# Last layer of a three-layer kernel: the local keys' projection moves ahead of the second half of the queries, and the compression's two halves go around the branch gates

## The chip, the cores and the metric

The kernel runs as one program on one NeuronCore of one Trainium2 chip. The metric is the device time of one execution in microseconds (us). Five engines run beside each other, each in its own program order, and meet at semaphores: TensorE (PE, with its weight loads shown apart as PEld), VectorE (DVE), ScalarE (ACT), GpSimd (POOL) and SyncE (SP), which here only issues transfers.

## The reference, cut to what matters

Two layers of a transformer (a neighbourhood attention, then a grouped-query attention) come first; they are not touched. The third layer works on 512 tokens of width 1024, and this is the part whose beginning the change reorders:

```
def hybrid_layer(x, norm_g, w_in, ...):
    h = rms_norm_2(x, norm_g)
    proj = h @ w_in
    (q, kc, vc, ks, vs, kw, vw, gl, g_nsa, rwkv_in, g_rwkv) = _split(proj, IN_SIZES)
    o_nsa = nsa_mixer(q, kc, vc, ks, vs, kw, vw, gl, cmp_pos_k, cmp_w1_k, cmp_w2_k, ...)
    o_nsa = o_nsa * jax.nn.silu(g_nsa)
    ...
def compress_blocks(kv, pos_emb, w1, w2):
    ch = kv.reshape(B, G, S // 16, 16, D)
    blk = jnp.concatenate([ch[:, :, :-1], ch[:, :, 1:]], axis=3) + pos_emb
    return jax.nn.silu(blk.reshape(B, G, -1, 32 * D) @ w1) @ w2
def nsa_mixer(...):
    k_cmp = compress_blocks(kc, pos_k, w1_k, w2_k)      # and v_cmp of vc
    p_cmp = masked_softmax(q @ k_cmp * SCALE, ...)      # compressed branch
    # block_fn, per 128 queries: selected branch (ks, vs) and local, windowed branch (kw, vw)
    g = jax.nn.sigmoid(gate_logits)                     # three gates a head, one per branch
    o = g[0] * o_cmp + g[1] * o_sel + g[2] * o_win
```

With 512 tokens every block is selected and the window holds all of them, so the kernel computes both the selected and the local branch as causal attention over all keys.

## The kernel before, in words

A projection with split numbers is done as three matmuls: each float32 operand is a rounded high part and the rest (low part), and high x high, high x low and low x high are summed in one PSUM bank. The weights come in pieces ("halves", 1 MB each where 256 columns wide, 0.5 MB where 128) through a ring in SBUF: four raw slots and two slots for high parts. For each piece, in the order in which `load` names them:

- SP (L2742) issues the piece's load, once the last user on PE of the piece four places earlier is done (`half_last[n - NRAW]`, set by `used3`, counted by the semaphore `filled`). SP issues strictly in this order.
- ACT copies it to the high slot (`high`, L1359), once it has landed and the split piece two before is used.
- POOL subtracts in four quarters, which leaves the low part in the raw slot (`lower`, L2607).
- PE waits for the low part (`need3`), or for its quarters (`gate_c`).

The weights of the compression's first layer (W1K and W1V, each in two pieces of 1 MB) are loaded through the same four slots but used in plain float32, so they need neither ACT nor POOL. `need` only waits for the landing.

PE writes into eight banks in turn. `begin` waits until the bank's tenant of eight keys ago has been emptied by ACT or DVE, `end` counts up `filled`, and `take` on the other side waits for that.

The order at the start of the last layer is written out by hand on each engine. On PE it was: Ckv (keys and values to be compressed), Csel (selected branch), Cq 0 and Cq 1 (queries, two halves), Cwin (local keys and values), each of the last four as four tiles of 24 matmuls; then Cbg (branch gates, key `bg`, one bank, 24 matmuls of 512 columns); then the compression's first layer `hid`, 32 matmuls a half, with the four small transposes of the gates (`bgT`, L854) between the halves; then the transposes of queries and keys (`qp`, `qr`, `kz`, L867 and L871, three banks for each of four token tiles); `hidT` (L876); and the output gate `gate_c(0)` (key `og`, weights Cog 0), which is followed by the compression's second layer (`kcmp`, `vcmp`), `gate_c(1)`, the compressed scores and so on.

ACT empties `sel`, `q0`, `q1` and `win` in that order, takes the tanh of the gates (L1649), empties `bgT`, takes the tanh of `hid` (L1653), and empties `qp`, `qr`, `kz`; the high part of Cog 0 is made ahead of token tile 2. DVE scales the gates (L2201), rotates queries and keys (L2213 to L2219), and finishes the gates and `hid` (L2222, L2225).

Of the kernel before, what the change touches and what calls it, by code (L numbers as in the profile page):

```python
# [33 lines left out]
P = 128  # L34
# [72 lines left out]
def program(nc, A, out):  # L107
    ctx = ExitStack()
    with ctx:
# [105 lines left out]

        for name, a, b in (("Ckv", 512, 768), ("Csel", 768, 1024), (("Cq", 0), 0, 256), (("Cq", 1), 256, 512),
                           ("Cwin", 1024, 1280), ("Cbg", 1280, 1408)):
            load(name, cols(w_in2, a, b), (KB, b - a))
        for n in range(2):
            for name, w in (("W1K", A["cmp_w1_k_2"][0]), ("W1V", A["cmp_w1_v_2"][0])):  # L220
                load((name, n), w[1024 * n:1024 * n + 1024].rearrange("(k p) n -> p k n", p=P), (8, 256), False)
        for n in range(2):
# [231 lines left out]
        def _(pe):  # L454
# [44 lines left out]
            def used3(name):  # L499
                half_last[HI[name]] = len(J) - 1  # L500
# [332 lines left out]
            tokens("Csel", "sel")  # L833
            tokens(("Cq", 0), "q0")
            tokens(("Cq", 1), "q1")
            tokens("Cwin", "win")
            need3("Cbg")
            fm3("bg", "v", "Cbg", 0, act2)
            used3("Cbg")


            pe.wait_ge(S("C_flat"), 2)
            b = begin("hid", "v", apart=True)
            for ii in range(16):
                for n, name in enumerate(("W1K", "W1V")):
                    if ii % 8 == 0:
                        need((name, ii // 8))
                    ins = mm(b[64 * n:64 * n + 64, 0:256], fl[:, n, ii * 64:ii * 64 + 64], W((name, ii // 8))[:, ii % 8, :],
                             ii == 0, ii == 15)
                if ii == 7:  # L850
                    pe.wait_ge(S("bg_tanh"), 1)
                    bt = begin("bgT", "a")
                    for i in range(NT):
                        turned_gates = nc.tensor.transpose(bt[:, i * 24:i * 24 + 24], thC[0:24, 0, i * P:(i + 1) * P],  # L854
                                                           ident[0:24, 0:24])
                    end(turned_gates)
# [6 lines left out]
            for i in range(NT):  # L863
                for name, src in (("qp", q2), ("qr", q2r)):
# [453 lines left out]
        def _(act):  # L1318
# [318 lines left out]
            for n in range(2):  # L1637
                high(HI[("Cq", n)] + 1)
# [11 lines left out]
            b = take(act, "bgT")  # L1650
            give(copy(gt[:, :, :], b[:, 0:96].rearrange("p (i n) -> p i n", i=NT)), "bgT")
# [172 lines left out]
        def _(dve):  # L1824
# [374 lines left out]

            b = take(dve, "bg")  # L2200
            give(TT(thC[0:24, 0, :], b[0:24, :], srow[0:24, :], ALU.mult), "bg")  # L2201
            evacuated(dve, ("win", NT - 1))
            for n, (src, dst) in enumerate(((q2, q2r), (kd, kd))):
# [16 lines left out]
                dve.wait_ge(S("C_rope"), 2 * n + 2)  # L2220
            evacuated(dve, "bgT")
            link(TS(gt[:, :, :], gt[:, :, :], 0.5, 0.5, ALU.mult, ALU.add))  # L2222
            b = take(dve, "hid")
            dve.wait_ge(S("C_thh"), 1)
            give(STT(hid_t, thh, 1.0, b[:, 0:256], ALU.add, ALU.mult), "hid")  # L2225
            scaled(("og", 0), Gn[:, 0, :])
            dve.wait_ge(S("C_clear"), 3)
# [362 lines left out]
        def _(pool):  # L2590
# [125 lines left out]
            nc.gpsimd.memset(kz[:, :, :, :, :], 0.0).then_inc(S("C_clear"), 1)  # L2716
            lower(HI[("Cq", 1)], HI[("Cog", 1)])
            pool.wait_ge(S("N_probs"), 4 * NSTEP)
# [12 lines left out]
        def _(sp):  # L2731
# [3 lines left out]
            for n, (src, (k, m)) in enumerate(halves):  # L2735
# [6 lines left out]
                sp.dma_start(dst, src).then_inc(raw_loaded[n % NRAW], 16)  # L2742
                if n == HI[("Cq", 1)]:
                    for i in range(NT):
# [44 lines left out]
```

## Time and profile before

| | us |
|---|---|
| three runs | 1226.94, 1227.66 (median), 1229.54 |
| the profiled execution | 1229.92 |
| its span, first to last instruction | 1228.1 |
| PE busy in it | 1140.7 (93%) |
| mean granted clock of PE | 0.984 |

The profiled execution is one more run, 2.26 us above the median. Its span leaves out 1.8 us around the first and last instruction. "Busy" is the time in which an engine had an instruction under way; a matmul's own duration is longer than its share of a stream, since matmuls overlap, so stretches are read from starts. The part that the change touches lies between 743 and 842 us of the span.

### The profile page before, as it was taken

The page shows a single profiled execution, that of the slowest core. Times are in us where ns is not written, and L with a number is a line of the kernel's source. Part 1 is how long each engine was busy: PE and PEld are TensorE (multiplying, and loading weights), DVE is VectorE, ACT ScalarE, POOL GpSimd, SP SyncE. Part 2 cuts the span into 40 slices and gives each one's busy share as a digit, 9 for nine tenths or more (in the row PEclk, how much of TensorE's full clock was granted, in tenths as well). Part 3 has the DMA queues.
Part 4 walks back from the last instruction along what each step waited for, and adds up shares of the span by engine and source line. Part 5 has one row for each costly group of instructions (what it writes and reads, how often), then busy time and mean ns, then how long its engine had stood idle before and what let it go on. Part 6 is the DMA issues. An engine that isn't in the chain of part 4 may idle for free.

```text
span 1228.1 us, 24858 instructions
## 1 busy us (share of the span) xinstructions
PE 1140.7 (93%) x10339; PEld 956.0 (78%) x10339; DVE 603.1 (49%) x1379; ACT 513.5 (42%) x1039; POOL 435.2 (35%) x375
## 2 busy tenths in 40 slices
PE   3999999999898999899998994988999999999995
PEld 3988887889898998665798994966777787678862
DVE  5000002841728257788417344027884897335547
ACT  4232224952424432688623353342884431233321
POOL 5744484884445435301345334330006341000000
PEclk9999999999999999999999997999999999999999
DMA  7433243323121222200231225262002232100001
GB/s 212 143 104 97 77 135 103 81 61 104 45 94 48 91 94 78 69 1 1 70 103 36 70 69 128 73 185 69 2 1 70 69 94 92 55 23 3 4 2 69
DMA packets 74394, 89.87 MB, mean 73 GB/s; under 512 B 3073, under 2 KB 67722, under 8 KB 74154
## 3 DMA queue, kind: packets, MB, share of 16 engines
q1 hardware_dynamic: 70136, 78.65, 20.4%
q0 software_dynamic: 2416, 8.26, 2.7%
q10 hardware_dynamic: 1730, 1.38, 0.6%
q8 instruction: 82, 1.34, 0.4%
q14 instruction: 30, 0.25, 0.1%
HBM read 84.01 MB, written 4.26 MB: 72 GB/s over the span
## 4 chain that ended last, share of the span: by engine, by line
PE 75%; DVE 11%; ACT 6%; issue 3%; POOL 2%; DMA 2%; ACTq 1%; DVEq 0%; POOLq 0%
PE bank L477 70%; PE bank L769 2%; ACT arena L1330 2%; POOL ring_parts L2607 1%; DVE stat L1856 1%; DVE stat L1857 1%; DVE arena L1875 1%; ACT ring_parts L1359 1%; PE bank L679 1%; PE bank L953 1%; DVE arena L1867 1%; ACT arena L1446 1%; DMA token_scales<-stat 1%; ACT arena L1709 1%; ACT arena L1339 1%
## 5 line engine op out<-in xcount | busy, mean ns | idle before, releaser
L2607 POOL TENSOR_TENSOR ring_parts<-ring,ring_parts 128x512 fp32r<-128x512 f32 (+1 forms) x236 | 310.6, 1349 | 421.7 <-ACT ring_parts L1359 330.2
L477 PE MATMUL bank<-ring_parts,hT_parts 128*128 128x256 f32 x1536 | 310.1, 285 | 8.4 <-ACT hT_parts L1364 3.6
L477 PE MATMUL bank<-ring_parts,arena_parts 128*128 128x256 f32 x1344 | 291.9, 286 | 21.1 <-POOL ring_parts L2607 16.4
L477 PEld LDWEIGHTS bank<-ring_parts,hT_parts 128*128 128x128 f32 x1536 | 247.6, 192 | 10.4 <-POOL ring_parts L2607 3.7
L477 PEld LDWEIGHTS bank<-ring_parts,arena_parts 128*128 128x128 f32 x1344 | 225.4, 192 | 23.3 <-POOL ring_parts L2607 16.7
L477 PE MATMUL bank<-hT_parts,ring_parts 128*128 128x512 f32 x692 | 231.2, 394 | 0.0
L477 PE MATMUL bank<-arena_parts,ring_parts 128*128 128x512 f32 x652 | 226.4, 399 | 2.8 <-POOL ring_parts L2607 2.8
L1330 ACT ACTIVATE arena<-bank 128x512 f32<-128x512 f32 (+5 forms) x295 | 139.9, 541 | 188.8 <-PE bank L477 184.9
L477 PE MATMUL bank<-arena 64*64 64x64 f32 (+7 forms) x2288 | 176.8, 300 | 7.7 <-ACT arena L1709 2.9
L477 PEld LDWEIGHTS bank<-arena 128*64 128x64 f32 (+3 forms) x2288 | 119.2, 144 | 52.8 <-issue 18.9
L477 PEld LDWEIGHTS bank<-hT_parts,ring_parts 128*128 128x128 f32 x692 | 130.6, 189 | 30.7
L477 PEld LDWEIGHTS bank<-arena_parts,ring_parts 128*128 128x128 f32 x652 | 123.8, 190 | 32.1 <-ACT arena L1330 3.0
L1359 ACT ACTIVATE ring_parts<-ring 128x2048 fp32r<-128x2048 f32 (+1 forms) x59 | 111.2, 1885 | 59.0 <-PE bank L477 57.5
L1926 DVE SCALAR_TENSOR_TENSOR arena<-arena,bank 128x512 f32<-128x512 f32 x8 | 5.5, 688 | 172.0 <-ACT arena L1434 172.0
L2624 POOL TENSOR_TENSOR hT_parts<-hT,arena_parts 128x512 fp32r<-128x512 f32 x16 | 20.4, 1285 | 89.6 <-ACT arena_parts L1385 89.5
L477 PE MATMUL bank<-ring,arena 64*64 64x64 f32 (+3 forms) x512 | 49.2, 303 | 1.1 <-DMA ring<-in_cmp_w_v 0.8
L2613 POOL TENSOR_TENSOR arena_parts<-arena,hT_parts 128x512 fp32r<-128x512 f32 x26 | 34.5, 1360 | 44.1 <-ACT hT_parts L1364 44.1
L1572 ACT ACTIVATE arena<-bank,stat 128x512 f32<-128x512 f32 x64 | 43.1, 686 | 12.8 <-PE bank L477 6.7
L1993 DVE TENSOR_TENSOR x<-x,bank 128x256 f32<-128x256 f32 x32 | 13.4, 420 | 70.8 <-PE bank L477 70.8
L2123 DVE TENSOR_REDUCE stat<-bank 128x1 f32<-128x512 f32 x64 | 39.7, 682 | 12.9 <-PE bank L477 12.9
L2015 DVE SCALAR_TENSOR_TENSOR arena<-arena,bank 128x256 f32<-128x256 f32 x32 | 13.4, 419 | 60.5 <-PE bank L477 54.8
L1493 ACT ACTIVATE arena<-bank 128x256 f32<-128x256 f32 x32 | 12.2, 382 | 63.7 <-PE bank L477 63.7
(259 smaller groups left out, 1425.1 us busy)
## 6 DMA issues: line engine op xcount, KB each, us to landing
ring<-in_a_w_in SPq DMA_DIRECT2D x16, 1024.0 KB, 5.4
ring<-in_w_in SPq DMA_DIRECT2D x15, 1024.0 KB, 5.5
ring<-in_b_w_in SPq DMA_DIRECT2D x10, 1024.0 KB, 5.1
ring<-in_ple_w_gate SPq DMA_DIRECT2D x8, 1024.0 KB, 5.2
arena<-rpb_rows POOLq DMA_DIRECT2D x16, 256.0 KB, 3.5
ring<-in_a_w_out SPq DMA_DIRECT2D x4, 1024.0 KB, 5.1
ring<-in_b_w_out SPq DMA_DIRECT2D x4, 1024.0 KB, 5.0
ring<-in_w_out SPq DMA_DIRECT2D x4, 1024.0 KB, 5.1
```

The costliest lines, as they stand in the source:

```text
L477: return nc.tensor.matmul(o, l, r, start=start, stop=stop)
L679: ins = nc.tensor.transpose(b[:, o:o + P], pA[:, u % 8, o:o + P], ident)
L769: ins = nc.tensor.transpose(b[:, k * P:(k + 1) * P], pB[u % 8][:, k * P:(k + 1) * P], ident)
L1330: return nc.scalar.activation(o, i, ACT.Copy, scale=scale)
L1359: nc.scalar.activation(rounded(high_slot(n)[:, 0:m]), raw_slot(n)[:, 0:m], ACT.Copy).then_inc(s_whi, 1)
L1572: give(nc.scalar.activation(pB[u % 8], b[:, :], ACT.Exp, bias=stat[:, c:c + 1], accum_out=stat[:, c + 8:c + 9]), key)
L1993: give(TT(xs, xs, b[:, 0:w], ALU.add), key)
L2015: give(STT(tp[:, u % 2, :], thp[:, u % 4, :], 1.0, b[:, 0:256], ALU.add, ALU.mult), key)
L2123: nc.vector.tensor_reduce(stat[:, 128 + u % 8:129 + u % 8], b[:, :], X, ALU.max, negate=True)\
L2607: nc.gpsimd.tensor_tensor(rounded(r), r, read_back(high_slot(n)[:, o:o + m // 4]), ALU.subtract)\
L2613: nc.gpsimd.tensor_tensor(rounded(v), v, read_back(tile_of(hTf, tag, i, hf)), ALU.subtract)\
L2624: nc.gpsimd.tensor_tensor(rounded(hT[:, j, :]), hT[:, j, :], read_back(o_high[:, T * j:T * j + T]), ALU.subtract)\
```

## The change: what it does

1. The pieces' order becomes Ckv, Csel, Cq 0, Cwin, Cq 1, W1K 0, W1V 0, Cbg, W1K 1, W1V 1, Cog 0, Cog 1. Before it was Ckv, Csel, Cq 0, Cq 1, Cwin, Cbg, W1K 0, W1V 0, W1K 1, W1V 1, Cog 0, Cog 1.
2. PE does Cwin ahead of Cq 1, then the first half of `hid`, then `bg`, then the second half of `hid`; `bgT` goes behind the transposes of token tile 0.
3. ACT empties `win` ahead of `q1`, makes the high part of Cog 0 behind `q1` and ahead of the gates' tanh, and empties `bgT` behind token tile 0.
4. DVE rotates first and then scales the gates; it finishes `hid` ahead of the gates.

```diff
-        for name, a, b in (("Ckv", 512, 768), ("Csel", 768, 1024), (("Cq", 0), 0, 256), (("Cq", 1), 256, 512),
-                           ("Cwin", 1024, 1280), ("Cbg", 1280, 1408)):
+        for name, a, b, n in (("Ckv", 512, 768, None), ("Csel", 768, 1024, None), (("Cq", 0), 0, 256, None),
+                              ("Cwin", 1024, 1280, None), (("Cq", 1), 256, 512, 0), ("Cbg", 1280, 1408, 1)):
             load(name, cols(w_in2, a, b), (KB, b - a))
-        for n in range(2):
-            for name, w in (("W1K", ...), ("W1V", ...)):
+            if n is not None:
+                for kv, w in (("W1K", ...), ("W1V", ...)):
...
+            pe.wait_ge(S("C_flat"), 2)
+            hid_bank = begin("hid", "v", apart=True)
+            hidden(0)
             need3("Cbg")
             fm3("bg", "v", "Cbg", 0, act2)
             used3("Cbg")
...
-                if ii == 7:
-                    pe.wait_ge(S("bg_tanh"), 1)
-                    bt = begin("bgT", "a")
...
-                    used3(("W1K", 0))
-                    used3(("W1V", 0))
-            end(ins, "hid")
+            used3(("W1K", 0))
+            used3(("W1V", 0))
+            end(hidden(1), "hid")
             used3(("W1K", 1))
             used3(("W1V", 1))
             pe.wait_ge(S("C_rope"), 4)
             for i in range(NT):
+                if i == 1:
+                    pe.wait_ge(S("bg_tanh"), 1)
+                    bt = begin("bgT", "a")
...
-            high(HI["Cbg"])
-            keys_values(1, "win")
+                if n == 0:
+                    high(HI[("Cq", 1)])
+                    keys_values(1, "win")
+            high(HI[("Cog", 0)])
             evacuated(act, "bg")
...
             for i in range(NT):
-                if i == 2:
-                    high(HI[("Cog", 0)])
+                if i == 1:
+                    b = take(act, "bgT")
```

(`hidden(n)` is the old loop over 16 pairs of matmuls, cut into two halves of eight.)

On PE, from the end of the gates' projection to the first transposes of queries, before (the matmuls `bank<-ring,arena` are `hid`, those of 24 columns `bgT`, `arena_parts` or `hT_parts` on the left is a projection by columns, here `bg`):

```order
L477 MATMUL bank<-arena_parts_52,ring_parts_51 128x512
L477 MATMUL bank<-ring,arena 64x256 [waits raw_loaded0,drained_by_scalar,C_flat]
L477 MATMUL bank<-ring,arena 64x256 [waits raw_loaded1]
L477 MATMUL bank<-ring,arena 64x256 x14
L854 MATMUL bank<-cst,arena 128x24 [waits drained_by_scalar,bg_tanh]
L854 MATMUL bank<-cst,arena 128x24 x3
L477 MATMUL bank<-ring,arena 64x256 [waits raw_loaded2]
L477 MATMUL bank<-ring,arena 64x256 [waits raw_loaded3]
L477 MATMUL bank<-ring,arena 64x256 x14
L867 MATMUL bank<-cst,x 128x128 [waits drained_by_scalar,C_rope]
```

and now:

```order
L477 MATMUL bank<-ring,arena 64x256 [waits raw_loaded3,drained_by_scalar,C_flat]
L477 MATMUL bank<-ring,arena 64x256 [waits raw_loaded0]
L477 MATMUL bank<-ring,arena 64x256 x14
L477 MATMUL bank<-arena_parts_52,ring_parts_51 128x512 [waits drained_by_scalar,weight_low_parts]
...
L477 MATMUL bank<-hT_parts_50,ring_parts_51 128x512
L477 MATMUL bank<-arena_parts_52,ring_parts_51 128x512
L477 MATMUL bank<-ring,arena 64x256 [waits raw_loaded2]
L477 MATMUL bank<-ring,arena 64x256 [waits raw_loaded3]
L477 MATMUL bank<-ring,arena 64x256 x14
L870 MATMUL bank<-cst,x 128x128 [waits drained_by_scalar,C_rope]
```

The gates' 24 matmuls now stand between the two halves of `hid`, where the four transposes stood; nothing stands between the gates and the second half.

On ACT, from the last copy of the third of the projections by tokens on, before (`ring_parts<-ring` is `high`, the 24x512 activation is the gates' tanh, 128x96 empties `bgT`, L1653 or now L1656 is the tanh of `hid`):

```order
L1330 ACTIVATE arena<-bank,stat 128x128
L1649 ACTIVATE arena<-arena 24x512 [waits drained_by_vector]
L1330 ACTIVATE arena<-bank 128x96 [waits filled]
L1653 ACTIVATE arena<-bank 128x256 [waits filled]
L1330 ACTIVATE arena<-bank 128x4x128 [waits filled,C_clear]
L1330 ACTIVATE arena<-bank 128x4x128 [waits filled]
L1330 ACTIVATE arena<-bank 64x4x128 [waits filled]
L1330 ACTIVATE arena<-bank 64x4x128
L1330 ACTIVATE arena<-bank 128x4x128 [waits filled] x2
L1330 ACTIVATE arena<-bank 64x4x128 [waits filled]
L1330 ACTIVATE arena<-bank 64x4x128
L1359 ACTIVATE ring_parts_51<-ring 128x2048 [waits filled,raw_loaded0]
```

and now:

```order
L1333 ACTIVATE x<-bank,stat 128x256
L1362 ACTIVATE ring_parts_51<-ring 128x2048 [waits filled,raw_loaded0]
L1654 ACTIVATE arena<-arena 24x512 [waits drained_by_vector]
L1656 ACTIVATE arena<-bank 128x256 [waits filled]
L1333 ACTIVATE arena<-bank 128x4x128 [waits filled,C_clear]
L1333 ACTIVATE arena<-bank 128x4x128 [waits filled]
L1333 ACTIVATE arena<-bank 64x4x128 [waits filled]
L1333 ACTIVATE arena<-bank 64x4x128
L1333 ACTIVATE arena<-bank 128x96 [waits filled]
L1333 ACTIVATE arena<-bank 128x4x128 [waits filled] x2
```

The high part of Cog 0, which waits for the load into raw slot 0, moved from behind token tile 1 to ahead of the gates' tanh, so the tanh, `hid` and all copies of transposes are queued behind that load.

On SP, from the copy of x to DRAM to the output gate's first load, before:

```order
L2746 DMA x_kept<-x 128x1024 [waits x_fin] x4
L2742 DMA ring<-in_w_in 128x8x256 [waits filled]
L2742 DMA ring<-in_w_in 128x8x128 [waits filled]
L2742 DMA ring<-in_cmp_w_k 128x8x256 [waits filled]
L2742 DMA ring<-in_cmp_w_v 128x8x256 [waits filled]
L2742 DMA ring<-in_cmp_w_k 128x8x256 [waits filled]
L2742 DMA ring<-in_cmp_w_v 128x8x256 [waits filled]
L2742 DMA ring<-in_w_in 128x8x256 [waits filled] x2
```

and now:

```order
L2750 DMA x_kept<-x 128x1024 [waits x_fin] x4
L2746 DMA ring<-in_w_in 128x8x256 [waits filled]
L2746 DMA ring<-in_cmp_w_k 128x8x256 [waits filled]
L2746 DMA ring<-in_cmp_w_v 128x8x256 [waits filled]
L2746 DMA ring<-in_w_in 128x8x128 [waits filled]
L2746 DMA ring<-in_cmp_w_k 128x8x256 [waits filled]
L2746 DMA ring<-in_cmp_w_v 128x8x256 [waits filled]
L2746 DMA ring<-in_w_in 128x8x256 [waits filled] x2
```

The gates' load (128x8x128, 0.5 MB) moved behind the first W1K and W1V; the second W1V is now freed by the end of `bg` in the new place, as the two loads behind it are.

## Rows read from the trace of the kernel before

**Rows 1.** Page, part 1: busy time, share of the span, instructions.

```profile
PE 1140.7 (93%) x10339; PEld 956.0 (78%) x10339; DVE 603.1 (49%) x1379; ACT 513.5 (42%) x1039; POOL 435.2 (35%) x375
```

**Rows 2.** Chain that ended last, 740 to 845 us: start, us, what.

```profile
738.18 9.53 DMA token_scales<-stat
...
753.96 5.95 POOL ring_parts L2607 x4
...
759.96 42.07 PE bank L477 x312
...
819.49 14.89 PE bank L477 x68
```

**Rows 3.** Timeline, PE: start, us, operation, [idle before, releaser].

```profile
796.29 0.40 PE L477 MATMUL bank<-arena_parts,ring_parts 128*128 128x512 f32 x1
```

**Rows 4.** The same view, PE, 801 to 820 us.

```profile
801.94 3.67 PE L477 MATMUL bank<-ring,arena 128*64 128x256 f32 x32
805.54 0.42 PE L854 MATMUL bank<-cst,arena 24*128 24x24 f32 x4
...
807.37 3.67 PE L477 MATMUL bank<-ring,arena 128*64 128x256 f32 x30 [0.83 <-DMA ring<-in_cmp_w_v]
810.97 1.09 PE L867 MATMUL bank<-cst,x 128*128 128x128 f32 x8
...
816.26 0.38 PE L876 MATMUL bank<-cst,arena 128*128 128x128 f32 x2
819.49 0.57 PE L477 MATMUL bank<-arena_parts,ring_parts 128*128 128x512 f32 x1 [2.84 <-POOL ring_parts L2607]
```

**Rows 5.** The same view, PE, around the second output gate.

```profile
826.78 0.45 PE L477 MATMUL bank<-arena,w 128*64 128x64 f32 x4
...
827.72 0.50 PE L477 MATMUL bank<-arena_parts,ring_parts 128*128 128x512 f32 x1
...
833.37 0.44 PE L477 MATMUL bank<-arena 128*128 128x64 f32 x3
```

**Rows 6.** Stretches: busy (x instructions) PE, PEld, DVE, ACT, POOL; clock; DMA share; GB/s.

```profile
760.00:765.00 5.00, 5.00 (x23) 5.00 (x24) 4.34 (x7) 0.00 (x0) 5.00 (x2) 0.50 0.00 0
819.50:823.10 3.60, 3.60 (x9) 2.83 (x10) 0.00 (x0) 3.53 (x9) 3.56 (x3) 0.53 0.02 5
823.10:826.70 3.60, 3.60 (x16) 2.70 (x15) 0.00 (x0) 1.54 (x1) 1.98 (x2) 1.00 0.00 0
```

**Rows 7.** Timeline, SP: issues of both W1V and the output gates.

```profile
785.18 0.37 SPq L2742 DMA_DIRECT2D ring<-in_cmp_w_v  x1
...
802.04 0.37 SPq L2742 DMA_DIRECT2D ring<-in_cmp_w_v  x1
806.00 6.07 SPq L2742 DMA_DIRECT2D ring<-in_w_in  x4
```

**Rows 8.** Line 2742, 802 to 803 us (W1V 1): issue to landing.

```profile
DMA to landing us min/median/max: 5.3/5.3/5.3
```

**Rows 9.** Line 2742, 806.3 to 806.8 us (Cog 0 and Cog 1): issue to landing.

```profile
DMA to landing us min/median/max: 5.5/6.8/8.1
```

**Rows 10.** Timeline, ACT, 796 to 825 us.

```profile
796.50 0.74 ACT L1330 ACTIVATE arena<-bank,stat 128x256 f32<-128x256 f32 x2 [2.10 <-PE bank L477]
802.76 0.63 ACT L1649 ACTIVATE arena<-arena 24x512 f32<-24x512 f32 x1 [5.53 <-DVE arena L2201]
...
811.08 0.38 ACT L1653 ACTIVATE arena<-bank 128x256 f32<-128x256 f32 x1 [4.82 <-PE bank L477]
811.72 4.34 ACT L1330 ACTIVATE arena<-bank 128x512 f32<-128x512 f32 x8 [0.26 <-PE bank L867]
816.09 1.91 ACT L1359 ACTIVATE ring_parts<-ring 128x2048 fp32r<-128x2048 f32 x1
818.03 4.81 ACT L1330 ACTIVATE arena<-bank 128x512 f32<-128x512 f32 x10
```

**Rows 11.** Timeline, POOL, 815 to 830 us.

```profile
818.08 4.98 POOL L2607 TENSOR_TENSOR ring_parts<-ring,ring_parts 128x512 fp32r<-128x512 f32 x4 [28.19 <-ACT ring_parts L1359]
```

More of the change, by code:

```diff
@@ L214, in program @@
         w_in2 = A["w_in_2"][0]
[L216 to L217 removed]
+        for name, a, b, n in (("Ckv", 512, 768, None), ("Csel", 768, 1024, None), (("Cq", 0), 0, 256, None),
+                              ("Cwin", 1024, 1280, None), (("Cq", 1), 256, 512, 0), ("Cbg", 1280, 1408, 1)):
             load(name, cols(w_in2, a, b), (KB, b - a))
[L219 to L221 removed]
+            if n is not None:
+                for kv, w in (("W1K", A["cmp_w1_k_2"][0]), ("W1V", A["cmp_w1_v_2"][0])):
+                    load((kv, n), w[1024 * n:1024 * n + 1024].rearrange("(k p) n -> p k n", p=P), (8, 256), False)
         for n in range(2):
@@ L834, in _, with hidden @@
             tokens(("Cq", 0), "q0")
+            tokens("Cwin", "win")
             tokens(("Cq", 1), "q1")
-            tokens("Cwin", "win")
+            def hidden(n):
+                for ii in range(8 * n, 8 * n + 8):
+                    for m, name in enumerate(("W1K", "W1V")):
+                        if ii % 8 == 0:
+                            need((name, n))
+                        ins = mm(hid_bank[64 * m:64 * m + 64, 0:256], fl[:, m, ii * 64:ii * 64 + 64],
+                                 W((name, n))[:, ii % 8, :], ii == 0, ii == 15)
+                return ins
+            pe.wait_ge(S("C_flat"), 2)
+            hid_bank = begin("hid", "v", apart=True)
+            hidden(0)
             need3("Cbg")
@@ L863, in _ @@
             for i in range(NT):
+                if i == 1:
+                    pe.wait_ge(S("bg_tanh"), 1)
+                    bt = begin("bgT", "a")
+                    for m in range(NT):
+                        turned_gates = nc.tensor.transpose(bt[:, m * 24:m * 24 + 24], thC[0:24, 0, m * P:(m + 1) * P],
+                                                           ident[0:24, 0:24])
+                    end(turned_gates)
                 for name, src in (("qp", q2), ("qr", q2r)):
@@ L1637, in _ @@
             for n in range(2):
-                high(HI[("Cq", n)] + 1)
+                high(HI["Cwin" if n == 0 else "Cbg"])
                 for l in range(2):
@@ L1655, in _ @@
             for i in range(NT):
-                if i == 2:
-                    high(HI[("Cog", 0)])
+                if i == 1:
+                    b = take(act, "bgT")
+                    give(copy(gt[:, :, :], b[:, 0:96].rearrange("p (i n) -> p i n", i=NT)), "bgT")
                 for name, dst in (("qp", qTp), ("qr", qTr)):
@@ L2220, in _ @@
                 dve.wait_ge(S("C_rope"), 2 * n + 2)
-            evacuated(dve, "bgT")
-            link(TS(gt[:, :, :], gt[:, :, :], 0.5, 0.5, ALU.mult, ALU.add))
+            b = take(dve, "bg")
+            give(TT(thC[0:24, 0, :], b[0:24, :], srow[0:24, :], ALU.mult), "bg")
             b = take(dve, "hid")
@@ L2225, in _ @@
             give(STT(hid_t, thh, 1.0, b[:, 0:256], ALU.add, ALU.mult), "hid")
+            evacuated(dve, "bgT")
+            link(TS(gt[:, :, :], gt[:, :, :], 0.5, 0.5, ALU.mult, ALU.add))
             scaled(("og", 0), Gn[:, 0, :])
@@ L2716, in _ @@
             nc.gpsimd.memset(kz[:, :, :, :, :], 0.0).then_inc(S("C_clear"), 1)
-            lower(HI[("Cq", 1)], HI[("Cog", 1)])
+            lower(HI["Cwin"], HI[("Cog", 1)])
             pool.wait_ge(S("N_probs"), 4 * NSTEP)
@@ L2742, in _ @@
                 sp.dma_start(dst, src).then_inc(raw_loaded[n % NRAW], 16)
-                if n == HI[("Cq", 1)]:
+                if n == HI["Cwin"]:
                     for i in range(NT):
```

18 lines of the change are left out of this document (1 added, 17 removed).

## The prediction

> **What bounds the kernel now.** I read the page's first part, then the chain that ended last around the change, then PE, SP, ACT and POOL one by one there. PE is busy 93% of the span [rows 1], so what counts is where PE waits or runs at its slower clock. Two places stand ahead of the output gate. The first, from 738 to 760 us, is the token scales' trip to DRAM and back and then POOL's four quarters of Cq 0 [rows 2]. The change moves nothing ahead of that: Cwin takes Cq 1's place in the list, with the same load, the same high copy and the same four quarters. The second is POOL's first quarter of Cog 0 at 818.08, for which PE stood idle 2.84 us ahead of `gate_c(0)` at 819.49 [rows 4, 11]. A smaller wait, 0.83 us at 807.37, is for the last W1V [rows 4]. Behind 819.49 PE carries the chain for 14.89 us [rows 2], so a delay at that point arrives whole at the compressed scores.
>
> The 2.84 us cost more than themselves. From 819.5 to 823.1 the granted clock was 0.53, the 1.2 GHz level, with 9 matmuls in 3.60 us; in the next 3.60 us it was 1.00, the 2.4 GHz level, with 16 [rows 6]. So `gate_c(0)` and what starts behind it took 826.78 - 819.49 = 7.29 us, and the same 24 matmuls of `gate_c(1)` took 833.37 - 827.72 = 5.65 us [rows 4, 5]. The difference, 1.64 us, is what I take for one short slow stretch.
>
> **The change part by part.**
>
> *Up to the gates.* Cwin and Cq 1 are 96 equal matmuls each, and they only swap. `bg` ran 796.29 to 801.94, 5.65 us [rows 3, 4]; half of `hid` ran 801.94 to 805.54, 3.60 us [rows 4]. The two swap too, so `bg` ends at 796.29 + 3.60 + 5.65 = 805.54 instead of 801.94. The gates' weights are now loaded when Cwin is used up, one projection ahead of `hid`, where SP issued the first W1V before, at 785.2 [rows 7]. With a whole megabyte's 5.3 us [rows 8], a whole high copy of 1.9 us [rows 10] and a whole low part of 5.0 us [rows 11], all too large for half a megabyte, they are ready by 797.2, and PE wants them at 799.9. I cost this at nothing; the cover is 2.7 us. The first W1V is issued a projection earlier and is hidden as well.
>
> *The second W1V.* Its raw slot belonged to the gates, free at 801.94. SP issued it at 802.04, it took 5.3 us [rows 7, 8], and PE covered most of that with half of `hid` (3.60 us) and the gates' transposes (0.35 us), so 0.83 us were left to wait [rows 4]. Now its slot belongs to the first W1K, whose use is counted at the end of `bg`, and the next work on PE is the half of `hid` that needs it. Issued at 805.65, it lands at 810.95, and all but one matmul of the second half wait for it. The wait is 811.0 - 805.6 = 5.4 us in place of 0.83. At full clock the second half (3.60 us) ends at 814.6, against 810.97 before [rows 4]: 3.6 us later.
>
> *The clock behind this wait.* The trace has no 5.4 us wait of PE here. Its nearest rows are the 2.84 us wait with one short slow stretch behind it, 1.64 us, and the long wait ahead of 759.96, behind which the clock was 0.50 for all of 760 to 765 [rows 2, 6], which is more slow time than the second half of `hid` needs: it would run at half rate throughout, 3.60 us more. From below it is nothing. I take the short stretch, since 5.4 is nearer to 2.84 than to 16: the second half ends at 814.6 + 1.64 = 816.2.
>
> The Trainium skill ("TensorE: Matmul & The Clock Gate", section "HAM oscillation — how this bites in real kernels") says that a wait for a transfer lets the gate close, so that what follows starts cold. It speaks against this change, which moves such a wait from 2.84 to 5.4 us; the trace agrees [rows 6]. The page "DMA: Bandwidth & Descriptors" ("Anatomy of one DMA") gives a fixed 2.0 us plus the bytes at 436 GB/s, 4.4 us for 1.05 MB; this trace has 5.3 [rows 8], and the measurement decides. By the page's figure, called an estimate, the wait would be 4.5 us and the end 0.9 us earlier.
>
> *From `hid` to the output gate, on PE.* The transposes took 810.97 to 816.64 (the last starts at 816.26 and lasts 0.38), 5.67 us; the gates' transposes now stand inside and add 0.42 [rows 4]: 6.1 us. That gives 816.2 + 6.1 = 822.3.
>
> *The same on ACT.* ACT now makes the high part of Cog 0 first. The load is issued right behind the second W1V; of the pair in the trace the first landed 5.5 us after its issue and the second 8.1 us [rows 9]. The second one's issue was 0.5 us later, so it landed 3.1 us behind the first. With W1V first at 810.95, Cog 0 lands at 814.1 (before: 811.5). High copy 1.92, gates' tanh 0.63, then `hid`: ACT is free for it at 816.7, in place of 811.08 [rows 10], and everything of ACT is queued behind. From there 0.38 for `hid`, 4.34 for the copies of two tiles, 0.25 for `bgT` [rows 10], the last an estimate of mine, half of one copy of 512 columns (4.81 / 10 = 0.48): the bank that `gate_c(0)` takes over from `kz` of tile 1 is free at 816.7 + 5.0 = 821.7. PE at 822.3 is later, by 0.6 us.
>
> *What is given back.* Cog 0's first quarter is ready at 814.1 + 1.92 + 1.3 = 817.3, so the 2.84 us wait is gone, and with it its slow stretch. `gate_c(0)` then takes 5.65 us: 822.3 + 5.65 = 828.0, against 826.78. That is +1.2 us: 3.6 (wait), 1.6 (clock) and 0.4 (`bgT`) are new, 2.84 and 1.64 are gone, and 0.1 is rounding.
>
> *Behind it.* ACT finishes the copies later: 8 more copies and two small ones, 4.81 us [rows 10], from 821.7 to 826.5, still ahead of 828.0. The high part of Cog 1 is then ready at 828.4 (before 824.65) and its first low quarter at 829.8; `gate_c(2)` starts behind 834, cover 4 us. DVE's new order ends at 817.6 and 819.9, and its next work comes at 828. All of this shifts with PE. So +1.2 us in all: 1229.92 + 1.2 = 1231.1 by the profiled execution, which lies 2.26 us above the median, so 1227.66 + 1.2 = 1228.9.
>
> **The rivals.**
>
> *A. Transfers share, slower.* If W1V no longer goes first but shares the engines with Cog 0 and Cog 1, issued within a microsecond of it, it takes what the second of a pair took, 8.1 us. For it: three whole megabytes are now issued together, where there were two. Against it: the first of the pair in the trace took 5.5 us, hardly above the 5.3 of a lone load [rows 8, 9]. The Trainium skill ("DMA: Bandwidth & Descriptors", "Queues, rings and completion order") says that descriptors are taken in ring order but that completion is not FIFO, which leaves this open. Price: second half of `hid` from 813.8, end 817.4 and with the slow stretch 819.0, gate from 825.1, end 830.8: +4.0, or 1231.7. It decides from a landing 6.6 us after the issue on, where the sum passes 2.5 us.
>
> *B. The clock stays slow for longer, slower.* If the second half runs at half rate throughout, it ends at 818.2; the gate starts at 824.3 and ends at 829.9: +3.2, or 1230.9. For it: the clock behind the long wait [rows 6]. Against: that wait was three times as long.
>
> *C. Better than the sum.* If the wait costs no slow stretch and Cog 0 lands as early as before, ACT is free at 814.3 and PE at 814.6 + 6.1 = 820.7; the gate ends at 826.4: -0.4, or 1227.3. For it: the 0.83 us wait cost no clock. Against: it needs both.
>
> *D. Really faster.* To gain 2.5 us, the gate has to end at 824.3, so the second half of `hid` would have to begin at 809.0, with W1V landing 3.3 us after its issue, and Cog 0 by 811.0. No row has that; the chance only holds what I have not seen.
>
> *E. The move does nothing, because the second W1V isn't late.* Only if its load were issued earlier; the list and the use counted at `bg`'s end exclude it.
>
> **How the numbers follow.** A change of 0.2%, 2.5 us, is about what a measurement of this kernel can tell from none. Chances: my sum 0.58, A 0.13, B 0.13, C 0.12, D 0.03, E 0.01. Within the sum's own range (1227.3 to 1230.6) some 0.05 fall over the bound, so slower is 0.13 x 0.9 + 0.13 x 0.7 + 0.05 = 0.26, faster 0.04 (D and a little of C), and the same 0.70. The range reaches down past C by the runs' own scatter, to 1226.4, and up to A, 1231.9.
>
> **What would show it.** In the new profile: PE idle about 5.4 us ahead of the second half of `hid`, with `in_cmp_w_v` named; a granted clock near half in or behind it; Cog 0's high copy on ACT ahead of the gates' tanh, beginning at about 814; no wait of PE for POOL ahead of `gate_c(0)`, which starts near 822.3 and ends near 828; everything behind shifted by about a microsecond. I am wrong if the wait is under 3 us or over 7, if the Cog 0 copy waits into 816, or if a further wait, in the transposes or ahead of `gate_c(2)`, shows.

## The result and the profile after

| | before | changed |
|---|---|---|
| median of 20 runs, us | 1227.99 | 1231.57 |
| median without the one disturbed run of each | 1227.97 | 1231.02 |
| lowest | 1226.23 | 1228.38 |
| span of the profiled execution | 1228.1 | 1230.7 |
| mean granted clock in it | 0.984 | 0.978 |

The ratio is 1.0025, with a 95% interval of 1.0015 to 1.0035: slower by 3.1 us, between 1.8 and 4.3. A repeat gave 1.0024 (1.0012 to 1.0037). The interval lies clear of no change. It straddles the 0.2% at which the prediction drew its bound. One disturbed run of each kernel (1873.53 and 1311.67 us) is left out of the ratio, and the second row leaves it out of the median. The changed kernel also scatters more: nine of its other runs lie between 1228.4 and 1230.1 us and ten between 1231.0 and 1234.7, while those of before lie between 1226.2 and 1229.8 but for one.

The traces start the queries' first half at different times (756.51 now, 759.96 in [rows 2]), and so do two traces of the kernel before (759.96 and 757.81), so the difference lies in earlier parts of the program that the change does not touch. Stretches are therefore measured from there. This is PE in the changed kernel, with the columns of [rows 4]:

```profile
756.51 0.80 PE L477 MATMUL bank<-ring_parts,arena_parts 128*128 128x256 f32 x2 [15.77 <-POOL ring_parts L2611]
```

```profile
801.99 0.65 PE L477 MATMUL bank<-ring,arena 128*64 128x256 f32 x2
807.71 5.85 PE L477 MATMUL bank<-ring,arena 128*64 128x256 f32 x30 [5.08 <-DMA ring<-in_cmp_w_v]
813.49 1.09 PE L870 MATMUL bank<-cst,x 128*128 128x128 f32 x8
...
814.95 0.42 PE L864 MATMUL bank<-cst,arena 24*128 24x24 f32 x4
...
819.29 0.38 PE L879 MATMUL bank<-cst,arena 128*128 128x128 f32 x2
819.43 0.48 PE L477 MATMUL bank<-arena_parts,ring_parts 128*128 128x512 f32 x1
...
825.16 0.45 PE L477 MATMUL bank<-arena,w 128*64 128x64 f32 x4
```

The gates end at 802.0. The first two of the second half's 32 matmuls run, then PE stands for 5.08 us until `in_cmp_w_v`, the second W1V, is there. The 30 matmuls behind it take 5.78 us (807.71 to 813.49), where [rows 4] had 3.60. The wait for POOL ahead of the output gate is gone. The clock tells why the second half is long (columns of [rows 6]):

```profile
802.00:807.70 5.70, 0.63 (x3) 0.18 (x2) 0.68 (x1) 0.00 (x0) 0.00 (x0) 0.79 0.78 244
807.70:812.20 4.50, 4.49 (x22) 2.59 (x24) 0.00 (x0) 1.50 (x1) 0.00 (x0) 0.50 1.10 349
812.20:813.50 1.30, 1.30 (x13) 0.61 (x9) 0.00 (x0) 0.93 (x2) 0.81 (x1) 1.00 0.44 139
819.70:825.30 5.60, 5.60 (x26) 4.29 (x26) 0.00 (x0) 5.53 (x10) 0.00 (x0) 1.00 0.03 8
```

From 807.7 to 812.2 PE was busy without a gap, but at 0.50, the 1.2 GHz level. The slow stretch was 6.8 us long: the clock fell at about 805.3, while PE stood still, and rose at about 812.1. The 2.4 us of it that fell into the wait cost nothing. At the output gate the clock is full, where [rows 6] had 0.53. SP and ACT:

```profile
792.73 0.37 SPq L2746 DMA_DIRECT2D ring<-in_cmp_w_k  x1
802.09 0.37 SPq L2746 DMA_DIRECT2D ring<-in_cmp_w_v  x1
802.50 2.08 SPq L2746 DMA_DIRECT2D ring<-in_w_in  x2
```

```profile
DMA to landing us min/median/max: 5.6/8.2/10.4
```

```profile
810.70 1.91 ACT L1362 ACTIVATE ring_parts<-ring 128x2048 fp32r<-128x2048 f32 x1 [17.12 <-DMA ring<-in_w_in]
812.52 0.61 ACT L1654 ACTIVATE arena<-arena 24x512 f32<-24x512 f32 x1
813.60 0.38 ACT L1656 ACTIVATE arena<-bank 128x256 f32<-128x256 f32 x1 [0.47 <-PE bank L477]
814.25 9.32 ACT L1333 ACTIVATE arena<-bank 128x512 f32<-128x512 f32 x19 [0.26 <-PE bank L870]
```

SP issued the second W1V at 802.09, Cog 0 at 802.50 and Cog 1 at 803.12. They landed 5.6, 8.2 and 10.4 us after their own issues. ACT waited 17 us for Cog 0, but was through with it and with the gates' tanh at 813.13, and then waited 0.47 us for `hid`. So ACT's early block cost nothing.

Around the compression the account is, each term from the starts above and in [rows 2 to 5]:

| stretch, us | before | changed | difference |
|---|---|---|---|
| first query matmul to the end of `bg` or first half, whichever is last | 45.58 | 45.48 | -0.10 |
| from there to the second half's stream | 1.83 | 5.72 | +3.89 |
| second half | 3.60 | 5.78 | +2.18 |
| to the output gate's first matmul | 8.52 | 5.94 | -2.58 |
| output gate | 7.29 | 5.73 | -1.56 |
| sum | 66.82 | 68.65 | +1.83 |

A second part of the difference lies far behind. The recurrent branch has 32 matmuls of two columns (`head_sums`), each with its own weight load. Here they are in the kernel before and the changed one, with the clock of the slow stretch that begins at them:

```profile
969.03 3.73 PE L477 MATMUL bank<-cst,arena 128*128 128x2 f32 x32 [0.60 <-ACT arena L1754]
```

```profile
964.80:973.30 8.50, 7.90 (x51) 6.79 (x50) 6.62 (x9) 6.74 (x10) 4.46 (x4) 1.00 0.41 123
973.30:976.70 3.40, 3.40 (x10) 2.62 (x9) 3.33 (x4) 3.40 (x8) 3.40 (x3) 0.50 0.01 2
```

```profile
967.92 5.87 PE L477 MATMUL bank<-cst,arena 128*128 128x2 f32 x32 [0.77 <-ACT arena L1758]
```

```profile
969.20:979.40 10.20, 10.20 (x36) 8.95 (x37) 8.80 (x13) 8.01 (x14) 5.80 (x4) 0.50 0.26 91
```

Before, they ran at full clock in 3.73 us and the slow stretch that followed was 3.4 us long. In the changed kernel it began 1.3 us into them and lasted 10.2 us.

Over the whole way from the first query matmul to the end of the span, this profile of the changed kernel is 6.1 us longer than the first of before (474.2 and 468.1 us). The second profile of each kernel, taken up below, differs by 1.7 us (469.7 and 468.0). So one pair of profiles does not give the difference of the medians, and the terms here show where the time goes, not how often.

### The profile page after: what moved, and what is told of

It is laid out like the page before. It is cut to its first block, busy times and chain, and to the rows that moved or that the text cites. A ratio compares the mean times of both kernels' runs of the same rounds, so it can differ in the third digit from the quotient of the medians.

```text
span 1230.7 us, 24859 instructions
## 1 busy us (share of the span) xinstructions
PE 1144.8 (93%) x10339; PEld 958.1 (78%) x10339; DVE 603.3 (49%) x1379; ACT 513.0 (42%) x1039; POOL 434.7 (35%) x375
## 4 chain that ended last, share of the span: by engine, by line
PE 76%; DVE 11%; ACT 5%; issue 2%; POOL 2%; DMA 1%; ACTq 1%; DVEq 0%; POOLq 0%
PE bank L477 70%; PE bank L769 2%; DVE stat L1860 1%; POOL ring_parts L2611 1%; ACT arena L1333 1%; DVE stat L1861 1%; PE bank L956 1%; DVE arena L1871 1%; DVE arena L1879 1%; PE bank L679 1%; ACT arena L1449 1%; ACT ring_parts L1362 1%; DMA token_scales<-stat 1%; ACT arena L1342 1%; ACTq L1328 1%
## 5 line engine op out<-in xcount | busy, mean ns | idle before, releaser
L477 PEld LDWEIGHTS bank<-ring_parts,hT_parts 128*128 128x128 f32 x1536 | 245.3, 190 | 10.4 <-POOL ring_parts L2611 3.7
L477 PEld LDWEIGHTS bank<-ring,arena 64*64 64x64 f32 (+2 forms) x512 | 24.1, 145 | 20.9 <-issue 13.1
```

The source lines that it names most:

```text
L477: return nc.tensor.matmul(o, l, r, start=start, stop=stop)
```

## The experiments

The theory was that the loss is the late load of the second W1V and the slow clock behind it. A rival put it on ACT, whose work is queued behind Cog 0. A second rival put part of it on the clock far behind. Each kernel has one profiled execution, and its ratio is to runs of the kernel before made beside it. Their median was 1227.94 us beside the swap, the filler, "slots released early" and "changed, Cog 0's high part back", 1228.21 beside the two delays, and 1227.28 beside both repeats and the remaining two. "Slots released early" and "changed, Cog 0's high part back" have 5 runs each, the others 10 to 12, and the changed kernel 20. "Compression stretch" is the time from the first query matmul to `vcmp`'s first matmul, by the starts in the trace: 67.19 us in before, 69.02 in the changed kernel. Some 0.5 us of it varies from one profile to the next whatever the kernel: the slow clock behind the long wait ahead of it reaches into it by a little more or less, and the end of the gates (or of the first half, whichever is last) came 45.6 and 45.0 us after the first query matmul in two profiles of before, and 45.5 and 45.0 in two of the changed kernel.

| kernel | median, us | ratio to before (95%) | compression stretch, us |
|---|---|---|---|
| changed | 1231.57 | 1.0025 (1.0015 to 1.0035) | 69.02 |
| changed, repeated | 1231.06 | 1.0024 (1.0012 to 1.0037) | 68.17 |
| before, repeated | 1227.57 | 0.9999 (0.9989 to 1.0009) | 66.37 |
| Cwin and Cq 1 swapped only | 1227.90 | 0.9996 (0.9987 to 1.0005) | 67.40 |
| changed + filler in the wait | 1229.38 | 1.0012 (1.0003 to 1.0021) | 66.84 |
| changed, Cog 0's high part back | 1234.81 | 1.0053 (1.0041 to 1.0066) | 72.39 |
| changed, slots released early | 1224.25 | 0.9964 (0.9950 to 0.9977) | 62.05 |
| the same, Cog 0's high part back | 1226.42 | 0.9993 (0.9980 to 1.0006) | 65.74 |
| before, Cog 0's high part early | 1224.92 | 0.9985 (0.9973 to 0.9997) | 63.71 |
| before + 1.5 us far behind | 1229.91 | 1.0015 (1.0003 to 1.0028) | 67.05 |
| changed + 1.3 us far behind | 1232.08 | 1.0037 (1.0023 to 1.0051) | 68.15 |

### The slots released early

```diff
-            hidden(0)
+            hidden(0).then_inc(S("hid_first"), 1)
...
-                if n >= NRAW:
+                if n - NRAW in (HI[("W1K", 0)], HI[("W1V", 0)]):
+                    sp.wait_ge(S("hid_first"), 1)
+                elif n >= NRAW:
                     sp.wait_ge(filled, half_last[n - NRAW] + 1)
```

> The changed kernel, with one thing else: the end of the compression's first half is counted by a semaphore of its own, and SP waits for that, not for the end of the gates' projection, before it loads the second W1V and Cog 0. Theory 1 (the loss is the second W1V's late load, and the slow clock behind the wait for it): the load is issued 5.65 us earlier, the wait of 5.1 us and its slow clock vanish, the second half of hid follows the gates at once and takes 3.6 us; the high part of Cog 0 is made early too, so the output gate starts 6 to 7 us earlier than in the changed kernel: 1223 to 1226 us, faster than the kernel before by 2 to 5 us. Theory 2 (the loss is ACT, whose tanh and copies are queued behind Cog 0's load): the load comes earlier here too, so this alone doesn't tell the two apart, but the trace does: under 2 the PE wait goes and yet waits for ACT remain ahead of the output gate, and the time stays over 1228.

```profile
792.77 0.37 SPq L2748 DMA_DIRECT2D ring<-in_cmp_w_k  x1
796.39 0.37 SPq L2748 DMA_DIRECT2D ring<-in_cmp_w_v  x1
796.80 28.27 SPq L2748 DMA_DIRECT2D ring<-in_w_in  x5
```

```profile
802.03 3.72 PE L477 MATMUL bank<-ring,arena 128*64 128x256 f32 x32
805.68 1.09 PE L870 MATMUL bank<-cst,x 128*128 128x128 f32 x8
...
807.56 0.42 PE L864 MATMUL bank<-cst,arena 24*128 24x24 f32 x4 [0.35 <-ACT arena L1654]
```

SP issues the second W1V at 796.39, when the first half ends, and the wait is gone: the second half starts with the gates' end and takes 3.65 us. What is left is 0.35 us for ACT's tanh. The compression stretch fell by 6.97 us against the changed kernel, which is the wait (5.08) and the slow clock (2.18) but for 0.3. The time is 0.36% below before, 4.4 us by the ratio and 3.7 by the medians, inside the expected 1223 to 1226, and the lowest median of all kernels here. This edit also brings Cog 0's load forward; what that part is worth is not separated. Theory 1 predicted this; under theory 2 waits for ACT would have remained, and there was one of 0.35 us.

### The swap alone

The pieces' order, `tokens`, ACT's copies and POOL's and SP's places follow the changed kernel for Cwin and Cq 1, and the rest is before's:

```diff
+            tokens("Cwin", "win")
             tokens(("Cq", 1), "q1")
-            tokens("Cwin", "win")
```

> The kernel before, with only Cwin and Cq 1 swapped, on every engine; the compression and the gates stay as they were. Theory 1: both are 96 equal matmuls whose weights are there in time, so the same time as before, within 1 us. Rival (the new order of the projections itself costs something, by the copy of x to DRAM or the rotation that waits for the queries' second half): slower than before by 1 us or more, with a wait of PE ahead of Cwin or of the transposes.

The stretch is 67.40 us against 67.19, the ratio 0.9996 (0.9987 to 1.0005). The swap costs nothing that can be measured.

### The wait filled

```diff
+            filled_up = begin(("qp", 0), "a")
+            for m in range(FILL):                    # FILL = 44
+                nc.tensor.transpose(filled_up[:, (m % 4) * P:(m % 4) * P + P], ident, ident)
             end(hidden(1), "hid")
```

> The changed kernel, with 44 transposes of the identity added on PE between the gates and the second half of hid (about 0.11 us each, 4.8 us), which keep PE busy while it would wait for the second W1V. They write to the bank that the first query transposes overwrite. Theory 1: the second half begins at the same time as in the changed kernel, but at full clock, and takes 3.6 in place of 5.8 us: 1.5 to 2.2 us faster than the changed kernel in that stretch. If the slow clock were not due to this wait: the same time as the changed kernel, or slower by what the filler overruns.

```profile
804.13 4.97 PE L858 MATMUL bank<-cst 128*128 128x128 f32 x44
809.03 4.34 PE L478 MATMUL bank<-ring,arena 128*64 128x256 f32 x32
813.30 1.09 PE L874 MATMUL bank<-cst,x 128*128 128x128 f32 x8
...
815.17 0.43 PE L868 MATMUL bank<-cst,arena 24*128 24x24 f32 x4 [0.34 <-ACT arena L1658]
```

```profile
804.30:809.30 5.00, 5.00 (x46) 4.75 (x44) 0.68 (x1) 0.00 (x0) 0.00 (x0) 1.00 0.78 244
809.30:813.30 4.00, 3.97 (x32) 2.20 (x31) 0.00 (x0) 0.61 (x1) 0.00 (x0) 1.00 1.10 354
```

With PE kept busy the clock stays at 1.00. The second half takes 4.27 us by its rows (809.03 to 813.30), some of it the wait of its first pair for the landing, which an issue at 804.33 and 5.3 us put at about 809.6. From the gates' end to the end of `hid` it is 9.17 us here, 11.50 in the changed kernel and 11.16 in its repeat, so the clock was worth 2.0 to 2.3 us there. The whole compression stretch is 2.18 us shorter than in the changed kernel and 1.33 shorter than in its repeat. By the ratios the time is 1.6 us lower, though the two intervals, 1.0003 to 1.0021 and 1.0015 to 1.0035, overlap. So the slow clock behind this wait is real in the profiles and worth about 2 us of its 7; the times agree with it but do not show it by themselves. At full clock `hid` ends ahead of ACT, and a wait of 0.34 us for the tanh shows, as with the slots released early.

### Cog 0's high part back at its old place

```diff
-            high(HI[("Cog", 0)])
             evacuated(act, "bg")
...
+                if i == 2:
+                    high(HI[("Cog", 0)])
```

> The changed kernel, with the high part of Cog 0 on ACT back at its old place, behind the copies of token tile 1. Theory 1: ACT was free ahead of hid in the changed kernel, so taking it out gains nothing there, and the wait for POOL ahead of the output gate comes back: high copy from about 5 us behind hid's end, first quarter 3.3 us later, so the output gate starts 2 us later than in the changed kernel, plus 1.6 us if the clock falls: slower than the changed kernel by 1 to 3.5 us. Theory 2 (ACT's queue was the loss): faster than the changed kernel by 1 us or more.

```profile
808.42 5.72 PE L477 MATMUL bank<-ring,arena 128*64 128x256 f32 x30 [4.77 <-DMA ring<-in_cmp_w_v]
814.07 1.09 PE L870 MATMUL bank<-cst,x 128*128 128x128 f32 x8
...
819.87 0.38 PE L879 MATMUL bank<-cst,arena 128*128 128x128 f32 x2
822.72 0.65 PE L477 MATMUL bank<-arena_parts,ring_parts 128*128 128x512 f32 x1 [2.47 <-POOL ring_parts L2612]
```

```profile
814.17 0.38 ACT L1655 ACTIVATE arena<-bank 128x256 f32<-128x256 f32 x1 [9.66 <-PE bank L477]
814.82 4.48 ACT L1333 ACTIVATE arena<-bank 128x512 f32<-128x512 f32 x9 [0.26 <-PE bank L870]
819.33 1.91 ACT L1362 ACTIVATE ring_parts<-ring 128x2048 fp32r<-128x2048 f32 x1
```

Both waits stand here: 4.77 us for W1V and 2.47 us for POOL. The stretch is 72.39 us, 3.37 longer than in the changed kernel and 4.22 longer than in its repeat, and the time rose by 3.4 us by the ratios, at the upper end of what was expected. ACT's queue was not the loss; its new order is what gave back the wait for POOL. The same edit on the kernel with early slots:

> The kernel with the first half of hid counted by its own semaphore (e1_free_early), and the high part of Cog 0 on ACT back behind token tile 1. Theory 1 (in e1 both the early release of the slots and the early high part work together): the wait for the second W1V stays away, but the wait for POOL ahead of the output gate is back, 2.5 us, with 1.6 us of slow clock: 2.5 to 4 us slower than e1_free_early, that is 1227 to 1229. Rival (the early high part only blocks ACT): as fast as e1 or faster.

It has the wait for POOL again (2.47 us, 812.3 to 814.80 in its trace), and a stretch 3.69 us longer than with both edits. The median is 2.2 us higher than with both, at 1226.4 a little under the expected range; by the ratios it is 3.6 us. So in the compression stretch the early slots are worth 6.65 us here (72.39 - 65.74) and the early high part 3.4 to 3.7.

### The early high part in the kernel before

```diff
-                if i == 2:
+                if i == 0:
                     high(HI[("Cog", 0)])
```

> The kernel before, with one thing else: ACT makes the high part of Cog 0 ahead of the copies of token tile 0, not ahead of tile 2. The load lands about when hid ends, so ACT waits little. Theory 1 (what the new kernel gained back ahead of the output gate is the 2.84 us wait for POOL and its slow clock): the wait goes, ACT's copies come 1.9 us later, the bank of tile 1's last copy is free at about 818.1 in place of 819.5, and the gate takes 5.65 in place of 7.29 us if PE's idle time no longer lowers the clock: 1.4 to 3 us faster than the kernel before. Rival (ACT's copies, pushed back, put the same wait elsewhere): no faster, within 1 us.

```profile
804.17 3.67 PE L477 MATMUL bank<-ring,arena 128*64 128x256 f32 x30 [0.63 <-DMA ring<-in_cmp_w_v]
807.77 1.09 PE L867 MATMUL bank<-cst,x 128*128 128x128 f32 x8
...
813.62 0.41 PE L876 MATMUL bank<-cst,arena 128*128 128x128 f32 x2
814.60 0.50 PE L477 MATMUL bank<-arena_parts,ring_parts 128*128 128x512 f32 x1 [0.57 <-ACT arena L1330]
```

```profile
807.88 0.38 ACT L1653 ACTIVATE arena<-bank 128x256 f32<-128x256 f32 x1 [4.62 <-PE bank L477]
808.40 1.92 ACT L1359 ACTIVATE ring_parts<-ring 128x2048 fp32r<-128x2048 f32 x1
810.22 9.18 ACT L1330 ACTIVATE arena<-bank 128x512 f32<-128x512 f32 x18
```

Cog 0 was issued at 803.00 and landed 5.3 us later, just as ACT was through with `hid` (808.26), so ACT did not wait for it. The 2.84 us wait became 0.57 us, for a bank that ACT still holds; the slow stretch at the gate is gone. The compression stretch fell by 3.48 us (2.66 against the repeat of before). The median fell by 2.4 us; the ratio says 1.8, between 0.4 and 3.3. So one moved line in the old order was worth about 2 us.

### The scatter, and the clock far behind

> The changed kernel once more, unaltered, for a second profile and times beside the experiments. Its runs so far lie in two groups, about 1228.4 to 1230.1 and 1231 to 1234.7 us. Theory 1a (the change's own cost is the 1.8 us that the first profile shows between the first query projection and the output gate; the rest of the median is a slow clock stretch in and behind the 32 matmuls of two columns near 968 us, which came out 10.2 us long in that profile against 3.4 in the kernel before): a profile of a run near 1229 has that stretch 3.4 or 6.8 us long and the same loss of 1.5 to 2.5 us around the compression. Rival (the change costs 3 us everywhere): the loss of 3 us lies in the first half of the last layer, whatever the later stretch.

> The kernel before once more, unaltered, for a second profile. Under theory 1a the slow stretch near 968 to 975 us is 3.4 or 6.8 us long and the span follows it; the stretch from the first query projection to the output gate's end is 67.2 us again, within 1 us. Rival: the stretch itself varies by as much as the change moves it, 2 us or more.

The repeat of the changed kernel was profiled in a run of 1230.94 us:

```profile
968.44 4.65 PE L477 MATMUL bank<-cst,arena 128*128 128x2 f32 x32 [0.77 <-ACT arena L1758]
```

```profile
971.00:977.80 6.80, 6.80 (x23) 5.74 (x23) 6.15 (x5) 6.73 (x13) 5.77 (x4) 0.50 0.19 65
```

Its stretch was 68.17 us, and the slow stretch at the 32 matmuls 6.8 us long. The repeat of before had 66.37 us, and full clock during the 32 matmuls (3.73 us) again. So around the compression the change costs 68.6 - 66.8 = 1.8 us in the means of two and two profiles, and the stretch itself varies by 0.8 us between runs of one kernel. Both profiled runs of the changed kernel (1232.44 and 1230.94 us) lie in or at the edge of its upper group of times. None near 1229 us was profiled, so whether the two groups differ by the later stretch stays open. From the first of the 32 matmuls to one fixed matmul behind the slow stretch (number 6600 in PE's order, added ones not counted), the traces have 26.63, 26.64 and 26.63 us in before, its repeat and the swap, and 29.85 and 28.23 us in the changed kernel and its repeat. In the profiles that accounts for the rest: in the means of two and two profiles the changed kernel takes 3.9 us more from the first query matmul to the end, 1.8 of it up to `vcmp` and 2.4 in this piece. What lies between varies by itself (142.2 and 142.1 us from the output gate to the 32 matmuls before, 142.8 and 141.2 in the changed kernel).

All twelve profiles fit one pattern, whatever the kernel. In five the clock fell 4.0 to 4.4 us behind the first of the 32, the slow stretch was 3.4 us long, and the piece took 26.6 us: before, its repeat, the swap, before with Cog 0's high part early, and the changed kernel with that part back, though its second half of `hid` ran slow. In six it fell 1.5 to 3.2 us behind, stayed low for 6.8 us, and the piece took 28.2 to 28.3: among them both kernels with early slots, where `hid` ran at full clock. In one, the changed kernel's first, it fell 1.3 us behind, the stretch was 10.2 us, and the piece took 29.9. Here are the 32 matmuls and the slow stretch with early slots, then with Cog 0's high part back:

```profile
960.75 5.14 PE L477 MATMUL bank<-cst,arena 128*128 128x2 f32 x32 [0.77 <-ACT arena L1758]
962.90:969.60 6.70, 6.70 (x24) 5.93 (x24) 5.69 (x4) 6.70 (x14) 5.81 (x4) 0.50 0.25 90
```

```profile
972.32 3.73 PE L477 MATMUL bank<-cst,arena 128*128 128x2 f32 x32 [0.77 <-ACT arena L1759]
976.40:979.80 3.40, 3.40 (x9) 2.66 (x9) 3.33 (x4) 3.40 (x8) 3.40 (x3) 0.51 0.00 1
```

So a longer slow stretch here does not need a slow `hid`, and the gain of the early slots was measured in spite of one.

To see whether a mere shift can do this, work was added ahead of the first projection of the recurrent branch, in code that the change leaves alone:

```diff
                 b = begin(key, consumer)
+                for m in range(DELAY if key == ("R", 12) else 0):    # DELAY = 14
+                    nc.tensor.transpose(b[:, (m % 4) * P:(m % 4) * P + P], ident, ident)
                 w = W3(name)
```

> The kernel before, with 14 transposes of the identity (1.5 us at full clock) added on PE ahead of the first projection of the recurrent branch, far behind the changed part; all engines' later work shifts by them. In the traces so far the slow clock stretch near the 32 matmuls of two columns began 4.0 to 4.4 us behind the first of them and lasted 3.4 us wherever the kernel was built like before, and began 1.3 to 3.2 us behind it and lasted 6.8 or 10.2 us in the changed kernel and its variants with a slow second half. Theory 1b (it matters when the work reaches these matmuls relative to the moments at which the clock switches, and a shift of 1.5 us alone moves it): the slow stretch begins about 2.7 us behind the first and lasts 6.8 us: slower than before by 2.5 to 3.5 us. Rival (plain sum): slower by 1.5 us, and the stretch stays 3.4 us long.

```profile
966.96 4.37 PE L478 MATMUL bank<-cst,arena 128*128 128x2 f32 x32 [0.60 <-ACT arena L1757]
```

```profile
969.90:976.70 6.80, 6.80 (x21) 5.64 (x21) 6.51 (x6) 6.35 (x13) 5.38 (x4) 0.50 0.17 59
```

The slow stretch began 2.9 us behind the first of them and was 6.8 us long, and the same piece took 28.24 us, 1.6 more than without the delay. The trace is as theory 1b has it. The time is slower by 1.8 us by the ratio, between 0.4 and 3.4, which holds the plain sum of 1.5 as well as 3 and lies nearer to the former. So the profile shows a longer stretch with a shift once, and the medians do not confirm it.

> The changed kernel, with 12 transposes of the identity (1.3 us) added at the same place. Theory 1b: the added 1.3 us moves the slow stretch's beginning from 1.3 to 2.5 us behind the first of the 32 matmuls to ahead of it or just behind it, or a switch later, so that in many runs it is 3.4 or 6.8 us long instead of 6.8 or 10.2: the median is the same as the changed kernel's or up to 1.5 us faster, in spite of the added work. Rival (plain sum): slower than the changed kernel by 1.3 us, about 1232.6.

The slow stretch was 6.8 us long, as in the changed kernel's repeat, and the piece took 28.29 us. Against the changed kernel the time rose by 1.5 us by the ratios (1.0037 against 1.0024 and 1.0025), near the plain sum of 1.3, though the intervals overlap. The gain that 1b allowed did not come.

## Why the prediction was right, and where it was not

The measured 1231.57 lies inside the range, near its upper end, and the sign of the likeliest sum, +1.2 us, was right, but its size was 1.2 where 3.1 was measured. "The same" had the largest chance, 0.70. The measured ratio of 1.0025 is on the slower side of the bound of 0.2%, but its interval reaches across it, so the measurement does not decide between the two. That the range held the time owes something to luck: its upper part was there for rival A, slower transfers, which did not happen.

- *Up to the gates* cost nothing, as said: the later of the gates and the first half of `hid` ended 45.6 us behind the first query matmul before and 45.5 now, and the swap alone measured 0.9996. The sum for the gates' weights has a slip: 785.2 + 5.3 + 1.9 + 5.0 is 797.4, not 797.2, and the cover 2.5 us, not 2.7. Nothing hangs on it; in the changed kernel's trace POOL was through with them at 789.1, 7.1 us ahead of their use.
- *The second W1V*: the prediction counted its 5.4 us from the gates' end to the second half's stream, and by that count 5.72 were measured, since the load landed after 5.6 in place of 5.3 us (5.08 of the 5.72 are idle time). The mechanism is shown by releasing its slot early, which removed it.
- *The clock behind this wait*: 1.64 us taken, 2.18 measured, the most mis-sized term of the local sum. The 3.4 us stretch was taken over from a shorter wait; here it was 6.8 us long, 4.4 of them behind the wait, and only the last 1.3 us of the second half ran at full clock. The filler shows that the wait causes it. Rival B, half rate throughout, went too far.
- *From `hid` to the output gate*: 6.1 us expected, 5.94 measured. PE was the later of the two, as expected: ACT stood waiting for `hid` for 0.47 us. Cog 0 was ready for ACT 8.7 us behind the gates' end, expected 8.6: the three loads landed one behind the other, and rival A fell, as did E with the wait itself.
- *What is given back*: the wait for POOL went, and the gate took 5.73 us, expected 5.65.
- The local sum was thus +1.2 expected and +1.8 measured in two pairs of profiles, the clock term being 0.5 short, the load's 0.3, and the way from `hid` to the gate 0.2 too long.
- *Behind it* is the step that failed: "All of this shifts with PE", which put everything behind the gate at nothing. The local signs that it named came, and none of its signs of being wrong. No work was added behind the gate either, but in the changed kernel's two profiles the slow clock at the 32 matmuls of two columns lasted 6.8 and 10.2 us in place of 3.4, and that piece took 1.6 and 3.2 us more. The prediction counted slow stretches only where the change moves a wait. That a shift alone can go with it is seen in one trace (before + 1.5 us). Why the changed kernel meets the longer stretch, and in how many of its runs, stays open, and the delay meant to undo it did not.

Rival C needed a wait without slow clock. The filler run makes that half true, and came to +1.4 us in the median. D did not happen, though its condition, an earlier load, is just what the early release supplied, and that kernel's median lay 3.7 us below before.

## What to carry to other kernels

When work is reordered around a ring of buffers, follow not only who uses a buffer but which event releases it: here the last of the compression's four loads was freed only by the end of the work just ahead of its user, and counting the earlier event by its own semaphore turned a loss of 0.25% into a gain of 0.36%, 3.1 and 4.4 us. Price a wait of PE with the slow clock behind it, here 2.2 us for a wait of 5.1, and look for where a queue ahead of a landed load is the real delay: one moved line on ACT was worth about 2 us. For sizes of a few microseconds, take at least two profiles of each kernel, since slow stretches far away differ from run to run.

## What the runs showed of the hardware that was not expected

- In the wait of 5 us that otherwise brought the clock to 0.50, 44 transposes of 128x128 in 4.9 us went with a granted clock of 1.00 throughout.
- In all twelve profiles the clock fell to 0.50 between 1.3 and 4.4 us behind the first of the 32 matmuls of two columns, and stayed there for 3.4 to 10.2 us, though PE's rows there count as busy. That these matmuls are the cause is not shown: no run leaves them out, and a wait of 0.6 to 0.8 us stands just ahead of them.
- Three loads of 1 MB that SP issued within 1.03 us landed 5.6, 8.2 and 10.4 us after their issues, about 3 us apart, with the first hardly delayed against the 5.3 us of a lone one [rows 8].
